# Expert scores in matmuls of 512 columns with their halves added on VectorE, and a GpSimd subtraction in four pieces

### What does this kernel compute?

```python
q = (hf @ w_q).astype(jnp.float32).reshape(t, PEER_HEADS, 2, PEER_QDIM // 2)
s = jnp.einsum('thsd,hskd->thsk', q, subkeys.astype(jnp.float32))
top_s, top_i = lax.top_k(s, PEER_TOPK)
...
act = jax.nn.gelu(jnp.einsum('thkd,td->thk', ub, hb).astype(jnp.float32))
return jnp.einsum('thk,thkd->td', (gb * act).astype(vb.dtype), vb)
```

### Which lines change?

The high and low part of h become one tensor, so that one matmul with the weights u_hi can run over both (512 columns): the first 256 columns of the PSUM bank collect u_hi h_hi and u_lo h_hi, the last 256 u_hi h_lo. ScalarE copies the last 256 to SBUF, VectorE adds the first 256 to them, and the gelu reads the sum in place. In the last slice the matmul with u_lo is put ahead of the wide one. A score bank is given free by the add and not by the gelu. GpSimd's subtraction for `w_q_lo` is issued as four instructions of two slices each; TensorE is still signalled once a tile, behind the last.

```diff
-        HH = at("h_hi", 47104, [P, KT, T], F32R)
-        HL = at("h_lo", 49152, [P, KT, T], F32R)
+        HB = at("h_hi_lo", 47104, [P, 2, KT, T], F32R)
+        HH = HB[:, 0, :, :]
+        HL = HB[:, 1, :, :]
...
                     if not first:
-                        pe.wait_ge(gelu_done, e - 1)
+                        pe.wait_ge(s_sum, e - 1)
+                    both = PS[:, 4 + b, :].rearrange("p (s t) -> p s t", s=2)
                     for k in range(KT):
-                        mm(PS[:, 4 + b, 0:T], UH[:, b, k, :], HH[:, k, :], start=(k == 0), stop=False)
-                        mm(PS[:, 4 + b, 0:T], UH[:, b, k, :], HL[:, k, :], start=False, stop=False)
-                        last = mm(PS[:, 4 + b, 0:T], UL[:, b, k, :], HH[:, k, :], start=False, stop=(k == KT - 1))
+                        if k == KT - 1:
+                            mm(PS[:, 4 + b, 0:T], UL[:, b, k, :], HH[:, k, :], start=False, stop=False)
+                        last = mm(both, UH[:, b, k, :], HB[:, :, k, :], start=(k == 0), stop=(k == KT - 1))
+                        if k < KT - 1:
+                            mm(PS[:, 4 + b, 0:T], UL[:, b, k, :], HH[:, k, :], start=False, stop=False)
                     last.then_inc(s_mm, 1)
...
-                    gp.tensor_tensor(WQL[:, n % 2, :, :], RING[:, slot, :].rearrange("p (k n) -> p k n", n=P),
-                                     WQH[:, n % 2, :, :].bitcast(F32), ALU.subtract).then_inc(wq_split, 1)
+                    raw = RING[:, slot, :].rearrange("p (k n) -> p k n", n=P)
+                    for k in range(0, KT, 2):
+                        last = gp.tensor_tensor(WQL[:, n % 2, k:k + 2, :], raw[:, k:k + 2, :],
+                                                WQH[:, n % 2, k:k + 2, :].bitcast(F32), ALU.subtract)
+                    last.then_inc(wq_split, 1)
...
                 def gelu(e, b):
                     act.wait_ge(s_mm, e + 1)
-                    return fn(GE[:, b, :], PS[:, 4 + b, 0:T], ACT.Gelu_apprx_tanh).then_inc(gelu_done, 1)
+                    fn(GE[:, b, :], PS[:, 4 + b, T:2 * T], ACT.Copy).then_inc(s_low, 1)
+                    act.wait_ge(s_sum, e + 1)
+                    return fn(GE[:, b, :], GE[:, b, :], ACT.Gelu_apprx_tanh).then_inc(gelu_done, 1)
...
                 def gated(e, b, i, first=False):
+                    dve.wait_ge(s_low, e + 1)
+                    v.tensor_tensor(GE[:, b, :], PS[:, 4 + b, 0:T], GE[:, b, :], ALU.add).then_inc(s_sum, 1)
                     dve.wait_ge(gelu_done, e + 1)
```

More of the change, by code:

```diff
@@ L322, in trunk @@
         v_used = sem("experts_summed")
+        s_low = sem("expert_scores_low_half_taken")
+        s_sum = sem("expert_scores_summed")
         in_ahead = [sem(f"u_ahead_loaded_{a}") for a in range(AHEAD)]
```

### Where does the old version spend its time?

One profiled execution on the slowest core, in us unless ns is written; L12 is line 12 of the kernel. 1 busy time (PEld: TensorE's weight loads), 2 busy tenths in 40 slices (PEclk: granted clock), 3 DMA queues, 4 the chain that ended last, 5 costly groups with the idle time before them and its releaser, 6 DMA issues.

```text
span 2218.2 us, 38436 instructions
## 1 busy us (share of the span) xinstructions
PE 2062.9 (93%) x12976; PEld 1867.8 (84%) x12976; DVE 1517.9 (68%) x3230; ACT 947.6 (43%) x1451; POOL 280.3 (13%) x309
## 2 busy tenths in 40 slices
PE   4898987899999999999978989779999999999997
PEld 3697976899999999999867979668999999999995
DVE  7876789666666667667577868985666666676664
ACT  3213327644444444654341242474444444444443
POOL 1000529300000000000020033590000000000000
PEclk8999989999999999999989999899999999999999
DMA  9358310255555555567464672004555555555552
GB/s 364 120 215 297 119 53 0 91 184 188 189 189 186 207 189 193 186 230 281 161 232 158 219 267 86 25 0 161 189 188 186 185 189 204 188 189 189 187 202 78
DMA packets 111548, 386.21 MB, mean 174 GB/s; under 512 B 12288, under 2 KB 18048, under 8 KB 110976
## 3 DMA queue, kind: packets, MB, share of 16 engines
q1 hardware_dynamic: 111488, 385.44, 48.9%
HBM read 381.73 MB, written 3.67 MB: 174 GB/s over the span
## 4 chain that ended last, share of the span: by engine, by line
PE 76%; DVE 9%; POOL 6%; issue 4%; ACT 3%; DMA 1%; SPq 0%; POOLq 0%; ACTq 0%; DVEq 0%
PE ps L787 32%; PE ps L780 10%; PE ps L779 10%; PE ps L778 10%; POOL onehot_key L886 5%; PE ps L563 3%; PE ps L688 2%; PE ps L714 1%; DVE w_ada_ring L1245 1%; POOL w_q_lo L876 1%; PE ps L724 1%; PE ps L726 1%; PE ps L725 1%; PE ps L523 1%; ACT w_q_hi L932 1%
## 5 line engine op out<-in xcount | busy, mean ns | idle before, releaser
L778 PE MATMUL ps<-h_hi,u_hi 128*128 128x256 f32 x1888 | 535.8, 284 | 6.3 <-DVE u_lo L1535 6.3
L780 PE MATMUL ps<-h_hi,u_lo 128*128 128x256 f32 x1888 | 536.6, 284 | 0.0
L779 PE MATMUL ps<-h_lo,u_hi 128*128 128x256 f32 x1888 | 536.6, 284 | 0.0
L778 PEld LDWEIGHTS ps<-h_hi,u_hi 128*128 128x128 f32 x1888 | 364.1, 193 | 15.6 <-issue 6.6
L779 PEld LDWEIGHTS ps<-h_lo,u_hi 128*128 128x128 f32 x1888 | 364.1, 193 | 9.0
L1114 ACT ACTIVATE v_hi<-weight_ring 128x1024 fp32r<-128x1024 f32 x236 | 250.2, 1060 | 271.7 <-PE ps L787 271.6
L780 PEld LDWEIGHTS ps<-h_hi,u_lo 128*128 128x128 f32 x1888 | 364.0, 193 | 0.0
L1550 DVE CAST gated_hi<-gated 128x256 fp32r<-128x256 f32 x236 | 69.7, 295 | 396.8 <-PE ps L787 396.6
L1535 DVE TENSOR_TENSOR u_lo<-weight_ring,u_hi 128x1024 fp32r<-128x1024 f32 x236 | 288.2, 1222 | 22.1 <-ACT u_hi L1109 18.8
L787 PE MATMUL ps<-v_hi,gated_hi 128*128 128x512 f32 x944 | 294.3, 393 | 2.0 <-DVE gated_lo L1552 2.0
L787 PE MATMUL ps<-v_lo,gated_hi 128*128 128x512 f32 x944 | 292.4, 391 | 0.0
(11 more groups left out here) (280 smaller groups left out, 2737.0 us busy)
## 6 DMA issues: line engine op xcount, KB each, us to landing
weight_ring<-in_u_tab_dram SPq DMA_DIRECT2D x236, 512.0 KB, 4.4
weight_ring<-in_v_tab_dram SPq DMA_DIRECT2D x236, 512.0 KB, 3.3
w_ada_ring<-in_w_ada_dram SPq DMA_DIRECT2D x80, 512.0 KB, 6.1
weight_ring<-in_w_in_dram SPq DMA_DIRECT2D x46, 512.0 KB, 3.5
weight_ring<-in_w_q_dram SPq DMA_DIRECT2D x32, 512.0 KB, 3.3
u_ahead<-in_u_tab_dram SPq DMA_DIRECT2D x20, 512.0 KB, 9.0
v_tail<-in_v_tab_dram SPq DMA_DIRECT2D x20, 512.0 KB, 9.5
weight_ring<-in_w_out_dram SPq DMA_DIRECT2D x16, 512.0 KB, 4.4
```

Source lines behind the costliest of these rows:

```text
L778: mm(PS[:, 4 + b, 0:T], UH[:, b, k, :], HH[:, k, :], start=(k == 0), stop=False)
L779: mm(PS[:, 4 + b, 0:T], UH[:, b, k, :], HL[:, k, :], start=False, stop=False)
L780: last = mm(PS[:, 4 + b, 0:T], UL[:, b, k, :], HH[:, k, :], start=False, stop=(k == KT - 1))
```

### How fast was the old version?

| | us |
|---|---|
| median of 3 runs | 2218.6 |
| the profiled execution | 2220.02 |
| its span | 2218.2 |
| TensorE matmul busy (PE) | 2062.9, 93% |
| TensorE weight load busy (PEld) | 1867.8, 84% |
| VectorE busy (DVE) | 1517.9, 68% |
| ScalarE busy (ACT) | 947.6, 43% |
| GpSimd busy (POOL) | 280.3, 13% |
| mean granted TensorE clock | 0.974 of full |

### Did it help?

Run time stayed within half a per cent, down by 0.2%.

| | before | after |
|---|---|---|
| median, 12 runs each, us | 2216.18 (2211.43 to 2220.36) | 2211.82 (2208.56 to 2213.96) |
| ratio, 95% interval | | 0.998 (0.9971 to 0.999) |
| span of the profiled execution, us | 2218.2 | 2208.0 |

The change makes the kernel 4.4 us faster (0.2%).

A forecast was written before the change was run, and what follows sets the result against it. TensorE was taken to bound the expert stream, 118 tiles in each of two layers. 2218.6 - 21 (score matmuls) + 1 (detour) + 3 (GpSimd pieces) = 2201.6 us; predicted 2201.5 us, range 2192 to 2211.

The forecast's parts named there:

- the first term: Expert stream, TensorE's score matmuls: eight fewer issues at 0.011 us each save 0.09 us a tile, 21 us over 236 tiles.
- TensorE sees nothing: Expert stream: the 1.0 us detour fits in VectorE's 1.71 us idle time, leaving 0.7 us, so TensorE is not delayed.
- the 1 us that was allowed: Allowance of 1 us for the 16 tiles that also carry the next layer's modulation products, where VectorE is fuller.
- I count 3 us: GpSimd's split in four pieces: 0.5 us more for each of 32 tiles, of which 3 us in all were counted.
- The strongest way to the other side: GpSimd pieces of 0.9 us, 3.6 a tile, expose 1.2 us on 32 tiles (38 us): about 2236 us; slower had chance 0.06.
- The start: The time of the kernel before from which the forecast's sum began: 2218.6 us.

The follow-up runs named there:

- the score part alone: The changed kernel with GpSimd's subtraction for w_q_lo in one instruction again: 2209.91 us, ratio 0.9954 (0.994 to 0.9968) to the kernel before.

### Why was the prediction wrong?

The forecast was 2201.5 us (2192 to 2211), 17 us less than a start of 2218.6. Measured were 2211.82 us, 4.4 us less than 2216.18. The direction was right, the size four times too large, and the time just outside the range. Of the 12.7 us that are missing from the forecast gain, 7 are in the score matmuls, about 3 in the detour through ScalarE and VectorE, and 2.5 in GpSimd's pieces.

**Main cause: the score matmuls gained 0.059 us a tile and not 0.09, because wide ones (512 columns) and narrow ones (256) take turns.** The step that failed is the first term, "8 x 0.011 = 0.09 us a tile, 21 us". It took the distance behind a matmul as a fixed cost plus its columns, whatever stands beside it: 0.228 to 0.230 us behind 512 columns, 0.120 behind 256. That was read from stretches in which all matmuls have one width. In the changed kernel each wide one is followed by a narrow one, and then the distance behind the wide one is 0.235 us and behind the narrow one 0.117, so the tile's scores fell from 2.872 to 2.813 us, 14 us in 236 tiles. With the same 16 matmuls grouped by width (7 wide, 8 narrow, 1 wide) the distances were 0.227 and 0.12, the scores 2.773 us, a gain of 0.099 us, and the kernel without the GpSimd pieces took 2196.1 us against 2216.6 before. In alternation it had been 2209.9 against 2218.1. So the fixed cost that the forecast read was there, and the turns took two fifths of its gain back. Putting the two parts of h side by side in memory left the distance behind a wide one at 0.235 us, so the jump in the moving operand is not the reason. What in TensorE makes the turns dear stays open.

The Trainium skill has the isolated gap of warm matmuls as N / 2.4 + 2.5 ns (TensorE: Matmul & The Clock Gate, Back-to-back issue gap). By this formula an estimate is 109 ns for 256 columns and 216 for 512; this case's 0.120 and 0.227 us lie above it. It says there that in a stream of weight loads and matmuls both set the spacing, with about 131 ns for 512 columns; here it is 227 ns, and the measurement decides. No run here left the weight loads out, so their share in the spacing is not shown.

**The detour: "TensorE sees nothing" was nearly right, and the 1 us that was allowed was too small.** The forecast left 0.7 us of VectorE's idle time a tile; 0.71 was measured, on average. That average hides 49 of the 236 tiles in which VectorE had little or no idle time left; before the change it was 3. The 1 us was meant for 16 tiles with modulation products, and by the recorded starts only one delay lies there, 0.3 us behind the last of them. The others fell in some of the ten tiles a layer in which VectorE also does the gated products of the tiles scored ahead: in all 2.4 us behind the scores of the changed kernel and 0.9 in the first mixing matmuls, 3.3 us. With the detour built into the kernel before, and its matmuls left as they were, the time rose by 4.2 us (1.6 to 6.9), and its trace shows 1.6 us of delays. Whether more than that is real stays open.

**The GpSimd pieces cost 5.5 us and not 3.** The duration was forecast well: 0.73 us a piece and 2.9 a tile, measured 0.733 and 2.93. The step that failed is the exposure, "I count 3 us". Put alone into the kernel before, the pieces made it 5.5 us slower (3.5 to 7.5), and TensorE's wait for `w_q_lo` rose from 3.6 us in 2 waits to 8.8 in 10. 32 tiles x 0.55 us are 17.6 us, and nearly a third of it showed. In the traces the stage of the queries is 2.1 us longer in each layer where the granted clock is alike, 4.2 us in all; 1.5 us more come in the second layer, where the clock fell once more for 3.4 us than it had before. The GPSIMD Engine Reference of the Trainium skill (Elementwise — side-by-side cycle accounting) describes a dispatch cost of each GpSimd instruction; this case has (4 x 0.733 - 2.379) / 3 = 0.18 us for one more instruction, which fits.

**The strongest way to the other side,** pieces of 0.9 us with all of it exposed, did not come: they took 0.73.

**The start** of the forecast's sum was a median of three runs, 2218.6; over twelve it is 2216.18. This moved the forecast time by 2.4 us towards the measured one, which was luck: the gain was off by 12.7 us, the time by 10.3.

The account of the whole: the score part alone made the kernel 10.2 us faster (7 to 13). Its trace has 14 us by shorter scores and 1.6 by the mixing behind them, which went from 2.748 to 2.741 us a tile, less 3.3 for the delays of the detour: 12 us. The pieces alone made it 5.5 us slower. Their sum is 4.7 us faster, and 4.4 was measured.

### What carries over to other kernels?

Take the cost of a matmul from a stretch in which its neighbours are those that it will have: a distance read among matmuls of one width did not hold when 512 and 256 columns took turns, and grouping them by width gave back 0.04 us a tile, 9.4 us in 236 tiles, about as much as the score change had brought. An instruction cut into pieces pays a fixed cost for each piece, and where its engine already makes the critical one wait at times, part of that shows. Two changes that are joined should be timed apart: here one gave 10 us, and the other took half of it back.

### What did the runs show of the hardware?

- The distance between the starts of two matmuls with 128x128 weights, at a granted clock of 1.00 (2.4 GHz): 256 columns among their like 0.120 us, 512 among their like 0.227, taking turns 0.117 behind the narrow and 0.235 behind the wide. It does not depend on whether the 512 columns are one run or two runs 8 KB apart: 0.235 us in turns with either, and 0.227 among their like both in the mixing (one run) and in the grouped scores (two runs).
- The price lies in the change of width, and it is there before the change too. Behind 24 narrow score matmuls the twelve wide ones of the mixing are followed after 0.233, 0.236, 0.228, 0.232 and 0.231 us and then seven times after 0.227 (medians by position, over 232 undisturbed tiles). In the grouped kernel the wide score matmuls, which come behind the wide ones of the mixing, are followed after 0.227 from the first on, and the lone wide one behind the narrow ones after 0.233. The first narrow one behind a wide one is followed after 0.113, so a single change from narrow to wide cost 0.025 us over five matmuls and the way back returned 0.008 in two; where nearly every score matmul changes the width, the scores of a tile came to 2.813 us instead of 2.773.
- Executions of one kernel on one core spread over 5 to 15 us, and the longer ones had the lower mean granted clock: of the changed kernel's twelve the fastest, 2208.56 us, at 0.976, the slowest, 2213.96 us, at 0.973; of 23 executions of the kernel before, 2212.42 us at 0.980 and 2221.16 at 0.972. A difference of 4 us therefore needs ten runs or so, and one profile of each side does not show it.
